# The second pass's query weights asked for in step 9, and two map products and table 17 ahead of x chunk 17

## The edit

On GpSimd, the four pieces of the second pass's query weights (`wq`, 4 MB in float32) are asked for in `s == 8`, behind the table of that step, and no longer in `s == 13` behind the key weights. In `s == 15` the order was x chunk 17, table 17, eight map products; it becomes two map products, table 17, x chunk 17, six map products.

```diff
@@ gpsimd, the loop over steps
+            if s == 15:
+                map1(0, s * 8)
+                map1(1, s * 8 + 1)
+                tables(n)
             if n < NSTEP:
                 e.wait_ge(s_pg, chunk_group("V", n - 2, 3) + 1)
                 for j in range(4):
                     piece(xbuf[n % 2], xT_d[n % 16], j).then_inc(s_xp[n % 2][j], 16)
-                tables(n)
+                if s != 15:
+                    tables(n)
+            if s == 8:
+                for j in range(4):
+                    piece(wq, win_d[1], j).then_inc(s_wq[j], 16)
             if s == 13:
                 e.wait_ge(s_ssq, 56)
                 for j in range(4):
                     piece(rows_w, win_d[3], j).then_inc(s_wk[j], 16)
-                for j in range(4):
-                    piece(wq, win_d[1], j).then_inc(s_wq[j], 16)
...
             if s in (15, 31):
-                for u in range(8):
+                for u in range(2 if s == 15 else 0, 8):
                     map1(s // 16 * 8 + u, s * 8 + u)
```

## The computation

```
h = _rmsnorm(x, pre_mix_g)
q, k, v, gu, gv = split(h @ w_in)          # 8192 x 2048 @ 2048 x 5120
q, k = _apply_rope(q), _apply_rope(k)      # cos/sin of each position
s = einsum(q, k) / 8;  p = softmax(s)      # two maps per head, 8 heads
w = p[:, :, 0] - lam * p[:, :, 1]
attn = _rmsnorm(w @ v) * (1 - lambda_init)
mix = concat([attn, gmlp_out]) @ w_out
x = x + _rmsnorm(mix);  x = x + _rmsnorm(swiglu(_rmsnorm(x)))
```

## Baseline

| | |
|---|---|
| median of three runs | 3087.07 us |
| profiled execution, its own time | 3066.36 us |
| its span (core 3, the slowest) | 3064.8 us |
| spans of the eight cores | 3042.6 to 3064.8 us |
| TensorE busy | 2927.7 us (96%) |
| VectorE, ScalarE, GpSimd busy | 1331.2, 1391.8, 220.5 us |
| mean granted TensorE clock, core 3 | 0.980 |

### Profiler output for the unedited kernel

One profiled execution on the slowest core, in us unless ns is written; L12 is line 12 of the kernel. 1 busy time (PEld: TensorE's weight loads), 2 busy tenths in 40 slices (PEclk: granted clock), 3 DMA queues, 4 the chain that ended last, 5 costly groups with the idle time before them and its releaser, 6 DMA issues.

```text
span 3064.8 us, 57265 instructions; the slowest of 8 cores (3042.6 to 3064.8 us)
## 1 busy us (share of the span) xinstructions
PE 2927.7 (96%) x20248; PEld 1457.0 (48%) x20248; DVE 1331.2 (43%) x2464; ACT 1391.8 (45%) x1805; POOL 220.5 (7%) x299
## 2 busy tenths in 40 slices
PE   5798999999999949999999999999999999999998
PEld 2344555555555524555555555544444444444443
DVE  5747555555555446343434343465103130212116
ACT  3355666666666635666666666744000000000013
POOL 1000001000010201101001010000000000000000
PEclk8899999999999979999999999999999999999999
DMA  9643665757564621352223131523852616263535
GB/s 200 170 87 83 144 126 134 146 131 143 135 133 94 115 56 39 56 114 51 65 40 76 39 76 30 111 101 132 144 105 42 111 28 124 42 110 55 96 97 165
DMA packets 68237, 302.49 MB, mean 99 GB/s; under 512 B 15232, under 2 KB 15360, under 8 KB 46976
## 3 DMA queue, kind: packets, MB, share of 16 engines
q0 software_dynamic: 29952, 161.76, 32.1%
q1 hardware_dynamic: 38016, 137.07, 13.9%
HBM read 438.49 MB, written 22.05 MB: 150 GB/s over the span
## 4 chain that ended last, share of the span: by engine, by line
PE 87%; DMA 5%; DVE 3%; issue 2%; ACT 2%; SPq 1%; POOL 1%; DVEq 0%; ACTq 0%; POOLq 0%
PE ps L553 19%; PE ps L393 16%; PE ps L420 14%; PE ps L417 13%; PE ps L572 10%; PE ps L378 9%; DMA rows<-x_rows 2%; PE ps L512 2%; PE ps L517 2%; DMA wq<-w_in 1%; PE ps L423 1%; DMA kvb<-bs 1%; DMA stage<-r_s 1%; SPq L1366 0%; SPq L1365 0%
## 5 line engine op out<-in xcount | busy, mean ns | idle before, releaser
L709 ACT ACTIVATE eb<-ps 128x1024 bf16<-128x1024 f32 x1024 | 990.8, 1022 | 271.1 <-PE ps L378 270.2
L1051 DVE TENSOR_TENSOR oacc<-ps,oacc 128x387 f32<-128x387 f32 x720 | 326.7, 509 | 606.9 <-PE ps L393 605.2
L393 PEld LDWEIGHTS ps<-kvb,eb 128*128 128x128 bf16 x8192 | 466.6, 98 | 226.6 <-issue 224.5
L393 PE MATMUL ps<-kvb,eb 128*128 128x129 bf16 x8192 | 559.0, 221 | 8.1 <-DVE oacc L1051 4.5
L378 PE MATMUL ps<-qt,kvb 64*128 64x512 bf16 x2048 | 312.6, 382 | 11.0 <-ACT eb L709 10.4
L792 ACT ACTIVATE sgt<-ps 128x512 f32<-128x512 f32 x44 | 26.3, 597 | 496.9 <-PE ps L553 496.9
L420 PE MATMUL ps<-wk,xc 128*128 128x512 bf16 x1024 | 241.2, 379 | 0.0
L417 PE MATMUL ps<-xc,rows 128*128 128x512 bf16 x1024 | 241.2, 379 | 0.0
L417 PE MATMUL ps<-xc,wk 128*128 128x512 bf16 x960 | 228.4, 381 | 0.0
L420 PE MATMUL ps<-wv,xc 128*128 128x512 bf16 x960 | 226.8, 379 | 0.0
L605 ACT ACTIVATE krope<-ps 128x512 f32<-128x512 f32 x144 | 85.8, 597 | 199.1 <-PE ps L417 123.4
(11 more groups left out here) (247 smaller groups left out, 3026.9 us busy)
## 6 DMA issues: line engine op xcount, KB each, us to landing
rows<-x_rows SPq DMA_DIRECT2D x62, 1024.0 KB, 8.4
xc<-x_t POOLq DMA_DIRECT2D x120, 512.0 KB, 13.1
oacc<-w_down POOLq DMA_DIRECT2D x8, 2048.0 KB, 24.5
tabr<-w_gu POOLq DMA_DIRECT2D x15, 1024.0 KB, 8.8
krope<-w_gu POOLq DMA_DIRECT2D x15, 1024.0 KB, 8.7
eb<-w_gu POOLq DMA_DIRECT2D x14, 1024.0 KB, 8.6
oacc<-x_rows SPq DMA_DIRECT2D x8, 1024.0 KB, 6.8
x_s<-oacc SPq DMA_DIRECT2D x8, 1024.0 KB, 4.7
```

Source lines behind the costliest of these rows:

```text
L393: ins = e.matmul(ps[:, b, c:c + 129], eb[:, B % 2, i, a * 128:(a + 1) * 128], vb[:, s % 2, 2 * half + i, h, 0:129], start=first and a % 3 ...
L709: e.activation(eb[:, B % 2, i, :], ps[:, 2 * i:2 * i + 2, :].rearrange("p a b -> p (a b)"), AF.Exp, scale=0.125).then_inc(s_ex, 1)
L1051: e.tensor_tensor(dst, ps[:, 4 + i, 0:w], dst, ALU.add).then_inc(s_oa, 1)
```

## On the chip

New time over old: 0.9959, so close to no change.

| | before | after |
|---|---|---|
| median of 20 runs | 3093.19 us | 3078.71 us |
| ratio of after to before (95% interval) | | 0.9959 (0.9945 to 0.9973) |
| profiled execution, its own time | 3066.36 us | 3078.85 us |
| TensorE's waits in `s` = 15, mean of the eight cores | 32.8 us | 5.9 us |
| TensorE's waits in `s` = 9 to 14, mean of the eight cores | 1.1 us | 16.3 us |

A forecast was written before the change was run, and what follows sets the result against it. The prediction took TensorE's 33.9 us wait in pass one's last step as the bound; removing it, plus 4 us of idleness and clock, less 5 us for another slowest core, nets 33 us: 3087 to 3054 us, range 3032 to 3080.

The forecast's parts named there:

- forecast gain: Whole kernel: net 33 us faster, so 3087 us becomes 3054 us.
- what TensorE waited for in `s` = 15: Pass one's last step: TensorE waits 33.9 us for ScalarE's eviction, behind VectorE and GpSimd's first map product; that wait goes.
- two small terms: After the wait, 4 us back from idleness and lost clock; 5 us subtracted because another core may become the slowest.
- x chunk 17 would still be in time: Last step: asked for about 20 us later, first used some 45 us into the step, which should be enough.
- the sum: Slowest core: 33.9 us of wait go, 4 us come back, 5 us subtracted; net 33 us.
- the unlikely other side: Steps 9 and 10: query weights compete, rotary outputs and x chunk 17 come late, 35 us and more given back: 3095 us.
- attacks twice: Last step's wait: moved query weights bring staging 17 forward some 15 us, and two map products no longer stand behind table 17.

## Looking back

### Why the prediction was right about the gain and wrong about the time

**The main cause of the outcome.** The change consists of two parts that remove the same wait, and one of them brings a cost of its own. The new order in `s` = 15 (two map products, then table 17, then x chunk 17) is alone worth ratio 0.9894 (0.9874 to 0.9914), about 32 us. With the query weights moved to `s` = 8 in addition, the kernel measured 0.9942 (0.9917 to 0.9966) on the same chip, 16.7 us slower (3054.03 against 3037.36 us), because 8 MB in flight at once delayed a 2 KB store that the next x rows stood behind. Over 20 runs the whole change gave 0.9959, 12.7 us: the time of 3078.71 us lies inside the stated range of 3032 to 3080, at its very end, with less than half of the forecast gain.

**Right: what TensorE waited for in `s` = 15.** The prediction put 33.9 us on the slowest core down to GpSimd, standing in order before table 17 with the first map product behind it. The timelines of before on core 3 show the middle of that chain: VectorE stands 35.97 us for the first map product, does the rotation that is next in its list (to L926), and only then can ScalarE evict (L605) what TensorE waits for.

```profile
1105.04 0.69 DVE L1066 TENSOR_TENSOR fin<-fin 128x512 f32<-128x512 f32 x1 [35.97 <-POOL fin L1246]
...
1109.47 0.60 ACT L605 ACTIVATE krope<-ps 128x512 f32<-128x512 f32 x1 [37.14 <-DVE kvb L926]
```

After the change that wait is gone on every core; the mean of all waits in the stretch fell from 32.8 to 5.9 us. The net gain that the prediction expected, 33 us, is about what the new order alone measured. Its two small terms (4 us back from idleness and clock behind the wait, 5 us off because another core becomes the slowest) nearly cancel and were not tested one by one.

**Right: x chunk 17 would still be in time.** The prediction had it asked for about 20 us later and still early enough. On core 3 it was asked for 22.8 us into the step (1135.14 us), where it was 2.0 us before, and on no core did TensorE wait for it.

**Wrong: the sum had no price for the 4 MB in their new place.** This is the step that failed. The prediction named the competition of the moved weights with rows, x and staging only as the unlikely other side, 35 us and more given back through late rotary outputs and a late x chunk 17; the sum held nothing for it. The cost was smaller and came another way. Measured, TensorE's waits in `s` = 9 to 14 rose from 1.1 to 16.3 us in the mean of the cores, and 113.7 of the 130.7 us of all cores were for banks that VectorE had to empty, not for rotary outputs. The path, on core 3: weights and x chunk 11 asked for together; the 2 KB store of row factors took 30.8 us to be followed by staging instead of 16.2 us; SyncE, in order, asked for the next x rows only then, at 824.33 us; VectorE stood 18.16 us before the first sum of squares; TensorE stood 13.95 us for the banks that VectorE had to empty. Leaving out the weights' transfer in the changed kernel gave 0.9912 (0.9897 to 0.9927), with 0 to 4.0 us of such waits. The Trainium skill, "DMA: Bandwidth & Descriptors", section "Issuing engines are not separate DMA queues", says that transfers begun by different engines run on the same DMA engines and interleave; the traces agree, since SyncE's small store was slowed by GpSimd's transfers: it was followed by staging after 8.6 to 15.5 us in the changed kernel without the weights and after 16.0 to 34.1 us with them.

**Wrong in the account, without harm to the sum: that the change "attacks twice".** The prediction had the earlier transfer and the new order both shorten the wait. The move alone does bring table 17 forward (on one core 10.97 us of waiting in place of 31.41 us) and removes most of TensorE's wait in `s` = 15, but with the new order there was nothing left for it to remove. Alone it measured 0.9977 (0.9962 to 0.9992): it earned that wait and paid for it with waits of 5.6 to 14.3 us in the steps behind the move.

**What could have been seen.** On core 3 the trace of before had the DMA engines busy for 0.65 of the time from 700 to 970 us (`s` = 8 to 12), SyncE waiting 216.2 us in 14 waits for its stores of row factors, and VectorE already waiting 9.0 us for rows between 700 and 1045 us. There was slack for 1 MB in a step, not for 4 MB: with the weights' four pieces spread over `s` = 5 to 8 the kernel measured 0.9914 (0.9894 to 0.9934).

**What stays open.** The new order with and without the move, timed on one chip, differ by 16.7 us in their medians and by 8.6 us in TensorE's mean waits. The two executions that were profiled differ by only 7.3 us, which the waits cover; no trace was taken of executions as far apart as the medians. Behind a stand TensorE also ran at granted clock 0.50 for some 4 us, so that 16 products took 2.12 us instead of 1.08 us. Why the move alone gained less than its waits fell is open too.

### What to carry to other kernels

When a transfer is moved out of one burst, price it where it lands: find the small transfer there that an in-order queue waits for, and what that queue asks for next. Split a moved load into pieces that fit the slack of a step, one a step, and test each part of a change alone, since two cures for one wait pay only once. Putting short work that others wait for ahead of a wait in an in-order list was here worth the whole gain, and cost nothing that could be measured.

### What the runs showed of the hardware

In `s` = 9, a 2 KB store of 512 four-byte elements took 7.4 to 17.6 us to be followed by the next transfer with one 4 MB load in flight (kernel before), and 14.0 to 34.1 us with 8 MB in flight (the changed kernel, profiled twice, and the move alone); its size said nothing about its time. The same burst behind the last of these stores and row loads, from `s` = 13 on, cost nothing that could be measured. Right behind a stand of 13.95 us TensorE was granted clock 0.50 for some 4 us, and then 1.00.
